# Decay matrices of a chunkwise mLSTM: the mask moved from TensorE to GpSimd's select, and -u of a row from two products instead of three

## The diff under test

The mask leaves TensorE: `D` tokens write minus u only, and after the exponentials GpSimd sets the two masked blocks of 128 columns of each decay matrix to zero in place; VectorE's multiplication waits for that. Minus u comes from two products: the first two bf16 parts lie one above the other in 128 partitions and are summed by a selector with two ones per column, and the third has its product as before. The constant masks, and their four GpSimd instructions at the start, are gone; VectorE makes the selector once and copies the second part of u once.

```diff
@@ pool_mixer (GpSimd), first in the walk over ORDER
+        if kind == "D":
+            u, h, d = t[1:]
+            G.wait_ge(S.xa, X_AT[t][1])
+            D = T.Dm[h % 2][:, 2 * u + d, :].rearrange("p (b n) -> p b n", b=3)[:, 0:3:2, :] if d == 0 else \
+                T.Dm[h % 2][:, 2 * u + d, :].rearrange("p (b n) -> p b n", b=3)[:, 1:3, :]
+            G.affine_select(D, D, [[0, 2], [1 - 2 * d, 128]], ALU.is_ge, 0.0, base=0, channel_multiplier=2 * d - 1).then_inc(S.dm, 1)
@@ pool_program
-    G.memset(T.mneg[0][:], 0.0).then_inc(S.pch, 1)
-    G.memset(T.mneg[1][:], 0.0).then_inc(S.pch, 1)
...
-    G.affine_select(T.mneg[0][:], T.mneg[0][:], [[1, 128]], ALU.is_ge, NEG, base=0, channel_multiplier=-1).then_inc(S.pconst, 1)
-    G.affine_select(T.mneg[1][:], T.mneg[1][:], [[-1, 128]], ALU.is_ge, NEG, base=0, channel_multiplier=1).then_inc(S.pconst, 1)
@@ pe_rows_out
-    for i in range(3):
-        inst = E.matmul(out, T.idb[0:64, r:r + 1].to_broadcast([64, 128]), T.nu[i][:, t0:t0 + n], start=(i == 0), stop=stop and i == 2)
-    return inst
+    E.matmul(out, T.sel[:, r:r + 1].to_broadcast([128, 128]), T.nu01[:, t0:t0 + n], start=True, stop=False)
+    return E.matmul(out, T.idb[0:64, r:r + 1].to_broadcast([64, 128]), T.nu2[:, t0:t0 + n], start=False, stop=True)
@@ pe_mixer, token D
-            pe_rows_out(k, ps[:, 0:256], r, 0, 256, False)
-            E.matmul(ps[:, d * 128:(d + 1) * 128], T.idb[:], T.mneg[d][:], start=False, stop=True)
-            pe_rows_out(k, ps[:, 256:384], r, (1 - d) * 128, 128, False)
-            E.matmul(ps[:, 256:384], T.idb[:], T.mneg[d][:], start=False, stop=True).then_inc(S.x, 1)
+            pe_rows_out(k, ps[:, 0:256], r, 0, 256)
+            pe_rows_out(k, ps[:, 256:384], r, (1 - d) * 128, 128).then_inc(S.x, 1)
@@ dve_gates_own
+    V.tensor_copy(T.nu01[64:128, :], T.nu1).then_inc(S.g_nu, 1)
@@ dve_mixer, token S
-            V.wait_ge(S.xa, X_AT[("D", u, h, 1)][1])
+            V.wait_ge(S.dm, 6 * h + 2 * u + 2)
@@ dve_program
-    V.wait_ge(S.pconst, 4)
+    V.wait_ge(S.pconst, 2)
...
+    ch.inc(V.tensor_tensor(T.sel[:], T.idb[:, 0:64], T.idb[:, 64:128], ALU.add))
```

More of the change, by code:

```diff
@@ L22 @@
 BIG = 3.0e4
-NEG = -1.0e30
 LAM_INIT = 0.8 - 0.6 * math.exp(-0.3 * 0)
@@ L94, in allocate @@
     T.onesb = sb("onesb", [128, 128], BF16)
-    T.mneg = [sb("mneg%d" % d, [128, 128], BF16) for d in range(2)]
+    T.sel = sb("sel", [128, 64], BF16)
     T.eps = sb("epst", [128, 1])
@@ L149, in allocate @@
         B.kx = at(tk + 6144, [2, 6, 256], BF16)
-    T.nu = [at(49152 + 512 * i, [256], BF16, 64) for i in range(3)]
+    T.nu01 = at(49152, [256], BF16)
+    T.nu1 = at(49664, [256], BF16, 64)
+    T.nu2 = at(50176, [256], BF16, 64)
     T.colo = at(50688, [7, 64])
@@ L241, in semaphores @@
         "pj", "pa", "pv",
-        "x", "xa", "xv", "dn", "dna", "s", "sd",
+        "x", "xa", "xv", "dn", "dna", "dm", "s", "sd",
         "qi",
@@ L748, in pool_program @@
     G, ch = nc.gpsimd, k.vp
-    G.memset(T.mneg[0][:], 0.0).then_inc(S.pch, 1)
-    G.memset(T.mneg[1][:], 0.0).then_inc(S.pch, 1)
     G.memset(T.idf[:], 1.0).then_inc(S.pch, 1)
     G.memset(T.onesf[:], 1.0).then_inc(S.pconst, 1)
-    G.wait_ge(S.pch, 3)
+    G.wait_ge(S.pch, 1)
     G.affine_select(T.idf[:], T.idf[:], [[-1, 128]], ALU.is_equal, 0.0, base=0, channel_multiplier=1).then_inc(S.pconst, 1)
-    G.affine_select(T.mneg[0][:], T.mneg[0][:], [[1, 128]], ALU.is_ge, NEG, base=0, channel_multiplier=-1).then_inc(S.pconst, 1)
-    G.affine_select(T.mneg[1][:], T.mneg[1][:], [[-1, 128]], ALU.is_ge, NEG, base=0, channel_multiplier=1).then_inc(S.pconst, 1)
     for b in range(4):
@@ L1065, in pe_gates_turn, with pe_rows_out @@
     inst.then_inc(done, 1)
-def pe_rows_out(k, out, r, t0, n, stop):
+def pe_rows_out(k, out, r, t0, n):
     T, E = k.T, k.nc.tensor
-    for i in range(3):
-        inst = E.matmul(out, T.idb[0:64, r:r + 1].to_broadcast([64, 128]), T.nu[i][:, t0:t0 + n], start=(i == 0), stop=stop and i == 2)
-    return inst
+    E.matmul(out, T.sel[:, r:r + 1].to_broadcast([128, 128]), T.nu01[:, t0:t0 + n], start=True, stop=False)
+    return E.matmul(out, T.idb[0:64, r:r + 1].to_broadcast([64, 128]), T.nu2[:, t0:t0 + n], start=False, stop=True)
 def pe_mixer(k):
@@ L1095, in pe_mixer @@
             r = row(u, h, d)
-            E.wait_ge(S.g_nu, 1)
-            pe_rows_out(k, ps[:, 0:256], r, 0, 256, False)
-            E.matmul(ps[:, d * 128:(d + 1) * 128], T.idb[:], T.mneg[d][:], start=False, stop=True)
-            pe_rows_out(k, ps[:, 256:384], r, (1 - d) * 128, 128, False)
-            E.matmul(ps[:, 256:384], T.idb[:], T.mneg[d][:], start=False, stop=True).then_inc(S.x, 1)
+            E.wait_ge(S.g_nu, 2)
+            pe_rows_out(k, ps[:, 0:256], r, 0, 256)
+            pe_rows_out(k, ps[:, 256:384], r, (1 - d) * 128, 128).then_inc(S.x, 1)
         elif kind == "IB":
@@ L1104, in pe_mixer @@
             ps = x_bank(k, t).bitcast(F32)
-            E.wait_ge(S.g_nu, 1)
-            pe_rows_out(k, ps[:, 0:256], row(2, h, d), 0, 256, True).then_inc(S.x, 1)
+            E.wait_ge(S.g_nu, 2)
+            pe_rows_out(k, ps[:, 0:256], row(2, h, d), 0, 256).then_inc(S.x, 1)
         elif kind == "S":
@@ L1864, in dve_gates_own @@
     V.scalar_tensor_tensor(out=T.g1[:, 5:6], in0=T.g1[:, 4:5], scalar=-1.0, in1=T.g1[:, 8:9], op0=ALU.mult, op1=ALU.subtract).then_inc(S.g_ao, 1)
-    ch.inc(V.tensor_scalar(T.nu[0][:], U, -1.0, None, ALU.mult))
+    ch.inc(V.tensor_scalar(T.nu01[0:64, :], U, -1.0, None, ALU.mult))
     ch.wait()
-    ch.inc(V.scalar_tensor_tensor(out=R, in0=U, scalar=-1.0, in1=T.nu[0][:], op0=ALU.mult, op1=ALU.subtract))
+    ch.inc(V.scalar_tensor_tensor(out=R, in0=U, scalar=-1.0, in1=T.nu01[0:64, :], op0=ALU.mult, op1=ALU.subtract))
     ch.wait()
-    ch.inc(V.tensor_copy(T.nu[1][:], R))
+    ch.inc(V.tensor_copy(T.nu1, R))
     ch.wait()
-    V.tensor_tensor(T.nu[2][:], R, T.nu[1][:], ALU.subtract).then_inc(S.g_nu, 1)
+    V.tensor_copy(T.nu01[64:128, :], T.nu1).then_inc(S.g_nu, 1)
+    V.tensor_tensor(T.nu2, R, T.nu1, ALU.subtract).then_inc(S.g_nu, 1)
 def dve_fill(k, u):
@@ L2175, in dve_program @@
     V.memset(T.eps[:], EPS).then_inc(S.vconst, 1)
-    V.wait_ge(S.pconst, 4)
+    V.wait_ge(S.pconst, 2)
     V.tensor_copy(T.idb[:], T.idf[:]).then_inc(S.vconst, 1)
     V.tensor_copy(T.onesb[:], T.onesf[:]).then_inc(S.vconst, 1)
+    V.wait_ge(S.vconst, 3)
+    ch.inc(V.tensor_tensor(T.sel[:], T.idb[:, 0:64], T.idb[:, 64:128], ALU.add))
     for g in range(3):
```

## The program it belongs to

```python
def step(carry, xs):                      # mlstm_chunkwise, chunks of 128
    C, n, m = carry
    qc, kc, vc, ic, fc = xs
    b = jnp.cumsum(fc, axis=-1)
    log_d = jnp.where(tril, b[..., :, None] - b[..., None, :] + ic[..., None, :], -jnp.inf)
    a = b + m[..., None]
    m_t = jnp.maximum(a, jnp.max(log_d, axis=-1))
    dmat = jnp.exp(log_d - m_t[..., None])
    inter = jnp.exp(a - m_t)
    s = jnp.einsum('bhtd,bhsd->bhts', qc, kc) * dmat
    num = jnp.einsum('bhts,bhsv->bhtv', s, vc) + inter[..., None] * jnp.einsum('bhtd,bhdv->bhtv', qc, C)
    ...
```

## Baseline

| what | value |
|---|---|
| TensorE busy over the span | 1116.5 us (89%) |
| VectorE, ScalarE, GpSimd busy | 461.1, 387.8, 76.5 us |
| line 1072 (rows out), 168 products, first to last start | 542.0 to 709.4 us |
| line 1099 and line 1101 (masks) | 24 products each |
| the two exponentials of a `D` token (lines 1542, 1543) | 0.47 and 0.36 us |

### Profiler output for the unedited kernel

How to read it: one execution, slowest core, us unless ns; L and a number is a source line. 1 busy time by engine, 2 the same in 40 slices (tenths; PEclk the granted TensorE clock), 3 DMA queues, 4 the chain that set the end, 5 groups by cost and what they waited for, 6 DMA issues and landing times.

```text
span 1258.6 us, 19957 instructions; the slowest of 8 cores (1241.3 to 1258.6 us)
## 1 busy us (share of the span) xinstructions
PE 1116.5 (89%) x7006; PEld 610.2 (48%) x7006; DVE 461.1 (37%) x992; ACT 387.8 (31%) x838; POOL 76.5 (6%) x141
## 2 busy tenths in 40 slices
PE   1399999999999989998999868888867999989998
PEld 0144434444434436555666534555534458546665
DVE  1331112312112466434445355566543235312211
ACT  2311110011110333333443446666564123311100
POOL 2000000000100000000000020111011000100000
PEclk9989999999999999999999878899977999989999
DMA  9972992045894103122143172200055905993211
GB/s 208 203 130 34 157 171 49 1 67 101 137 172 91 19 18 67 34 68 60 47 97 68 53 117 43 44 26 27 10 98 89 157 1 87 169 178 71 51 39 63
DMA packets 30451, 104.46 MB, mean 83 GB/s; under 512 B 7892, under 2 KB 17236, under 8 KB 21780
## 3 DMA queue, kind: packets, MB, share of 16 engines
q0 software_dynamic: 15920, 81.60, 38.7%
q1 hardware_dynamic: 14436, 21.59, 5.3%
HBM read 173.22 MB, written 11.55 MB: 147 GB/s over the span
## 4 chain that ended last, share of the span: by engine, by line
PE 72%; DMA 12%; ACT 7%; issue 4%; DVE 4%; POOL 1%; ACTq 0%; DVEq 0%; POOLq 0%
PE ps L836 13%; PE ps L914 9%; PE ps L1032 9%; PE ps L953 7%; PE ps L1339 7%; DMA wring<-f1w 6%; PE ps L973 5%; PE ps L1021 4%; DMA arena<-w_ada 4%; PE ps L1016 4%; PE ps L1275 3%; DMA wring<-f2w 2%; ACT arena L1628 2%; PE pst L1072 2%; PE ps L1353 2%
## 5 line engine op out<-in xcount | busy, mean ns | idle before, releaser
L836 PE MATMUL ps<-hh,wring 128*128 128x512 bf16 x1056 | 235.3, 383 | 15.4 <-DVE hh L1705 9.6
L1738 DVE TENSOR_TENSOR arena<-arena,ps 128x512 bf16<-128x512 f32 (+1 forms) x110 | 69.6, 634 | 306.4 <-PE ps L836 215.6
L836 PEld LDWEIGHTS ps<-hh,wring 128*128 128x128 bf16 x1056 | 102.6, 99 | 145.8 <-issue 27.9
L1426 ACT ACTIVATE arena<-ps 128x512 f32<-128x512 f32 (+1 forms) x110 | 60.9, 554 | 327.2 <-PE ps L836 231.2
L1032 PE MATMUL ps<-hh,wring 128*128 128x512 bf16 (+1 forms) x704 | 140.8, 350 | 3.4 <-ACT arena L1456 1.9
L953 PE MATMUL ps<-hh,wring 128*128 128x512 bf16 (+1 forms) x704 | 118.3, 331 | 7.0 <-DMA wring<-f2w 6.1
L914 PE MATMUL ps<-arena 128*128 128x512 bf16 x528 | 114.8, 379 | 0.0
L1032 PEld LDWEIGHTS ps<-hh,wring 128*128 128x128 bf16 x704 | 66.5, 100 | 62.7 <-issue 17.3
L953 PEld LDWEIGHTS ps<-hh,wring 128*128 128x128 bf16 x704 | 69.3, 99 | 55.5 <-issue 12.2
L914 PEld LDWEIGHTS ps<-arena 128*128 128x128 bf16 x528 | 51.4, 98 | 62.1 <-issue 0.4
L1021 PE MATMUL ps<-wring,hh 128*128 128x256 bf16 x576 | 72.7, 283 | 0.1
(11 more groups left out here) (240 smaller groups left out, 1291.1 us busy)
## 6 DMA issues: line engine op xcount, KB each, us to landing
arena<-w_ada POOLq DMA_DIRECT2D x18, 1024.0 KB, 17.3
wring<-w_ml POOLq DMA_DIRECT2D x14, 1024.0 KB, 8.7
wring<-f1w POOLq DMA_DIRECT2D x8, 1024.0 KB, 39.9
wring<-f2w POOLq DMA_DIRECT2D x8, 1024.0 KB, 14.9
arena<-w_mg POOLq DMA_DIRECT2D x6, 1024.0 KB, 25.3
arena<-f1w POOLq DMA_DIRECT2D x8, 704.0 KB, 21.2
arena<-f2w POOLq DMA_DIRECT2D x4, 1408.0 KB, 28.0
nC<-stage SPq DMA_DIRECT2D x16, 256.0 KB, 2.2
```

The source lines that it names most:

```text
L836: inst = E.matmul(ps[:, 0:n], wv[:, kc, j * 128:(j + 1) * 128], T.hh[:, g, kc, 0:n], start=(kc == 0), stop=(kc == KC - 1))
L1426: A.activation(out=T.sil[idx % 2][:, 0:n], in_=T.ps[2 * (idx % 3)][:, 0:n], func=AF.Silu).then_inc(S.sil, 1)
L1738: V.tensor_tensor(dst, T.sil[idx % 2][:, 0:n], T.ps[2 * (idx % 3) + 1][:, 0:n], ALU.mult).then_inc(S.mul, 1)
```

## On the chip

Faster: a run takes 0.8% less time than it did.

The kernel takes 1246.68 us (median of 6 runs, 1244.49 to 1250.32) against 1255.05 us before (6 runs, 1254.0 to 1257.48): 8.4 us less by the medians. The ratio is 0.992, with a 95% interval from 0.9902 to 0.9939, so 7.7 to 12.3 us.

The account below looks back on a forecast made before the run. TensorE was taken to bound the mLSTM heads. Savings of 6.2 us (decay tokens), 0.9 (inter-chunk) and 0.6 to 1 (start), less 1 to 2 for VectorE waiting, gave 1249.0 us, between 1245.5 and 1253.0.

Parts of the forecast that it names:

- the gain's place: The four mLSTM heads, about 541 to 730 us, where TensorE sets the pace: busy 45.35 of 47 us in the second.
- the price of a token: TensorE's time for one decay token in the mLSTM heads: from 1.02 to 0.76 us, 6.2 us saved over 24 tokens.
- The saving in the inter-chunk tokens: mLSTM heads: one third product less in each of 8 inter-chunk tokens, 8 times 0.11, 0.9 us saved.
- The later stages were put at nothing: Stages after the mLSTM heads start from that stage and should shift with it; no gain of their own was forecast.
- I allow 1 to 2 us there, for VectorE waiting: First and last head, where fills are sparse: 1 to 2 us lost as VectorE waits and holds up the next tokens.
- The way to a slower kernel: At 12 score tokens VectorE waits 1.1 us for both selects, TensorE behind it: 13 us lost, 1260 us; slower had 0.07.
- The gain "at the start": Kernel start: GpSimd issues its first loads without two selects and two memsets, some 0.6 to 1 us saved.
- the loads set the start: Condition on the start's gain of 0.6 to 1 us: GpSimd's first loads must determine how long the start takes.

## Looking back

### Why the prediction was half right: the gain's place and the price of a token held, three smaller terms did not

**Main cause.** The kernel is faster because each of the 24 decay tokens takes TensorE 0.74 us in place of 1.02 in a stretch that TensorE sets, and little of it is given back: from the first to the last row product the stage went from 166.7 to 159.5 us (mean of 8 cores), 7.2 of the 9.3 us by which the mean core got shorter. With the widths that the tokens have, this is their columns: 640 of 1408 are gone, at 0.053 us per 128 that is 0.27 us. The four changes between 64 and 128 contraction rows, 0.10 to 0.11 us each, are still there. Over five kernels the stage follows the price of a token: at 1.02, 0.86, 0.74, 0.70 and 0.34 us a token it took 166.7, 161.0, 159.5, 156.5 and 147.3 us.

**The price of a token was right.** It was forecast as 0.76 us, worked out from two sizes of the row products in the old trace; the new trace has 0.74. The saving in the inter-chunk tokens was half right. Four of the eight stand alone and went from 0.43 to 0.11 + 0.21 us, the 0.11 forecast. The other four stand in pairs: such a pair took 0.76 us for six products and takes 0.74 for four, since the six shared one entry and one exit. Together 7.1 us were forecast for the stage; 24 x 0.28 and 4 x 0.11 are 7.2.

**The later stages were put at nothing: this step failed, and it was the largest.** The prediction had them start earlier and "shift with it". From the end of the stage to the end of the kernel, in code that the change doesn't touch, the mean core took 3.1 us less (545.2 to 542.1). The time at the lower granted clock fell there from 61.7 to 57.4 us, and half of the difference, 2.1 us, is about what a busy TensorE loses by it: eight 512-column products took 3.53 us at 1.2 GHz and 1.83 at 2.4. A second trace of the kernel before gives 544.2 us, and five variants of the changed kernel 543.2 to 544.2, so about 1 us lies within what executions of one kernel differ by, and the kernel after is the low end. Whether the change has a part of some tenths up to 1 us in it stays open. The prediction had no term for the granted clock, and its range too little room for it.

**"I allow 1 to 2 us there, for VectorE waiting" named a cause that the runs don't show.** The prediction took this off for GpSimd's select in the heads with few fills. With every select done twice the stage took 159.6 us against 159.5. One select takes 0.41 us, less than the 0.5 forecast; at a score token of the second head VectorE came to the multiplication 0.6 us after the select had ended (592.89 and 592.27 us), and the one place where it waited for a select, 3.6 us in the first head, is one where it had waited 3.7 us for the exponential before. So the stage gained 7.2 us and not 5 to 6. But 1.0 us of that is half of the time by which the lower clock got shorter in the stage (11.1 to 9.0 us); without it the gain is 6.2 us, 1 us short of TensorE's account. That the allowance has this size is luck: the select is not shown to cost it, and what does stays open. The way to a slower kernel that was named, VectorE waiting for both selects at each of 12 score tokens, 13 us, did not happen.

**The gain "at the start" had the wrong sign.** Forecast were 0.6 to 1 us won, because GpSimd issues its first loads without four instructions ahead of them. It does issue them earlier, at 1.92 instead of 2.42 us, but the loads of the token data then land later: on one core the first after 19.8 us instead of 13.3, the last after 48.8 instead of 43.2. The first feed-forward product came 1.3 us later (66.7 against 65.4 us), since the chain of the start then ended in the token loads and no longer in the weight loads. With the four instructions put back on scratch, the token loads landed after 13.0 and 43.6 us, the chain ended in the weight loads again, and the product came at 65.1 us. The forecast's condition was that "the loads set the start"; they do, but the loads that end it are in another queue, and an earlier issue in one queue made the other's land later.

**The sum.** The mean core gained 9.3 us where the kernel was forecast to gain 6.1: 1 to 2 us more than forecast in the stage, 3.1 behind it, and about 2 less at the start. The slowest core, which sets the kernel's time, gained 8.4 us by the medians and 10.0 by the ratio (0.8% of 1255); the range went up to 9.6 us of gain and was too narrow on the fast side. With half of the change in time at the lower clock taken off behind the start, the mean core gained 5.4 us. That this is near the forecast is in part luck, since the allowance and the start were wrong too.

**What the prediction didn't see.** It knew the price of a change of row count and used it only to show that the number stays four. With the mask moved alone and three products of 64 rows kept, a token has two such changes, 0.60 + 0.10 = 0.70 us, and the stage took 156.5 us, 3.0 less than with the whole change (2.3 less with half of the time at the lower clock taken off each). The selector, alone, also shortens the stage, from 166.7 to 161.0 us (3.2 us likewise); with the third part at 64 rows it pays only while the masks, with their 128 rows, stand between the row products anyway. With all products at 128 rows, the third part padded by 64 rows of zeros, four products take 0.34 us, the stage 147.3 us, and the kernel 0.9838 (0.9812 to 0.9865) of the time before. The Trainium skill, TensorEngine Tiling (Array Packing), section "Key Properties", says that changing the tiling mode drains TensorE. The trace agrees, if going from 128 to 64 rows is such a change, which no run here shows: 0.16 us for a product of 128 columns right behind a product with the other row count, 0.06 behind one with the same.

### What to carry to other kernels

Price small products by two terms, their columns and the changes of contraction rows between neighbours, the next large product included; where the second term dominates, pad the odd one with zero rows rather than save columns, and try the halves of a change apart, since they may not add up. A latency added on an idle engine is free as long as the consumer gets to it later: read both end times in the timeline, and don't charge an allowance without them. Where loads of several queues run at once, an earlier issue in one can be a later landing in another, as at this start, and the chain of the start names the one that counts. And a forecast of one per cent needs room for the granted clock: here it moved parts of the kernel that the change doesn't touch by about 2 us.

### What the runs showed of the hardware that was not expected

- Between products of one row count, a change of weights costs nothing that shows: 0.06 us for a selector product of 128 columns behind one with other weights and also 128 rows. Between 64 and 128 rows it costs 0.10 to 0.11 us, each way.
- GpSimd's select takes 0.41 us for 256 columns of bf16 against 0.29 for 128: 0.12 us for the second 128, so 0.17 us would stand at any size, if it is linear, an estimate from these two sizes.
- Issuing weight loads 0.5 us earlier moved the landing of a 2 MB load in another queue by 6.5 us on one core, from 13.3 to 19.8 (5.1 us in the mean of eight cores), and three more of the same start by about 5.5 us on that core.
- In the attention and in the first and last head, where TensorE waits for other engines, the lower clock was granted for varying lengths, 57.4 to 61.7 us behind the decay stage; in the second head, busy 45.35 of 47 us, the granted clock was 1.00.
